# Store of x behind the first token weights, ScalarE's first copies in another order, two modulation uses later

## The diff under test

SP issues the four transfers of bv0 (and the wait on the two `wide` blocks ahead of them) before the store of x and the masks. ScalarE, after `first_norm`, splits only the first two pieces of bv0, takes lowrank0, waits for the store of x, takes the four tiles of bqk0 with no split between, then waits for the masks and goes on with bv0. The counts that TensorE waits for follow this order (`START_TAKEN`: lowrank0 first, then bqk0 0 to 3). The two modulation uses in lowrank0's slots are gone there; every step of the plan moves two places on, and the last two places are slots 0 and 1 of ak0's first tile. VectorE adds key_mask to the bands between aq0 and ak0 and no longer ahead of bv0.

```diff
@@ -400,6 +400,7 @@
         groups_before = {name: us[0].g0 for name, us in phase.items()}
 
         START_BANKS = {("bqk0", 0): 1, ("bqk0", 1): 3, ("bqk0", 2): 0, ("bqk0", 3): 6, ("lowrank0", 0): 2}
+        START_TAKEN = {("lowrank0", 0): 1, **{("bqk0", n): 2 + n for n in range(4)}}
         taken = {"act": 0, "dve": 0, "silu": 0}
         bank_user = {}
         tokens = 0
@@ -431,9 +432,10 @@
                         (u.out,) if (u.name, u.n) in START_BANKS else (2 * u.pair, 2 * u.pair + 1))
                 u.before.append(sorted({bank_user[key] for key in keys if key in bank_user}))
                 taken[by] += 1
-                u.free.append((by, taken[by]))
+                count = START_TAKEN.get((u.name, u.n), taken[by])
+                u.free.append((by, count))
                 for key in keys:
-                    bank_user[key] = (by, taken[by])
+                    bank_user[key] = (by, count)
         own_banks = [(tokens + i) % 4 for i in range(OWN_STEPS)]
         OWN_PRODS = taken["dve"]
 
@@ -548,8 +550,8 @@
         halves_at = {}
         half_plan = [("use", m) for m in range(KD)] + [("turn", 0)] + [("use", KD + m) for m in range(KD)] + [("turn", 1)]
         half_places = [(name, n, slot) for name, n, slots in (
-            ("lowrank0", 0, (0, 1)), ("bv0", 0, (1, 3, 5, 7)), ("bv0", 1, (1, 3, 5, 7)),
-            ("aq0", 0, (0, 1)), ("aq0", 1, (0, 1)), ("aq0", 2, (0, 1)), ("aq0", 3, (0, 1))) for slot in slots]
+            ("bv0", 0, (1, 3, 5, 7)), ("bv0", 1, (1, 3, 5, 7)),
+            ("aq0", 0, (0, 1)), ("aq0", 1, (0, 1)), ("aq0", 2, (0, 1)), ("aq0", 3, (0, 1)), ("ak0", 0, (0, 1))) for slot in slots]
         for (name, n, slot), step in zip(half_places, half_plan, strict=True):
             halves_at[phase[name][n].i, slot] = step
         more = [u.i for l, g in ((0, 0), (0, 1)) for u in phase[f"gu{l}{g}"] + phase[f"down{l}{g}"]][1:]
@@ -885,12 +887,12 @@
             for k in range(KD):
                 first_mod_columns(1, k)
             bqk_halves(1)
+            sp.wait_ge(mod_full, HALF_DONE + 2)
+            columns("bv0", src, 2048)
             sp.wait_ge(tr_free, KD)
             sp.dma_start(x_kept, x[:].rearrange("p k t -> p (k t)")).then_inc(x_spilled, 16)
             for dst, src_mask in masks:
                 sp.dma_start(dst, src_mask).then_inc(masks_loaded, 16)
-            sp.wait_ge(mod_full, HALF_DONE + 2)
-            columns("bv0", src, 2048)
             columns("aq0", src, 0)
             columns("ak0", src, 512)
             columns("bg0", src, 2560)
@@ -1611,8 +1613,6 @@
             start_units(0)
             turn_rows(1)
             start_units(1)
-            for slot in range(2):
-                half_steps(phase["lowrank0"][0], slot)
             token_units(phase["bv0"], mix)
             feature_units("aq0", mix=mix)
             feature_units("ak0", mix=mix)
@@ -2177,12 +2177,13 @@
                     run(phase[f"down0{g}"], squares_of(2) if g + 1 == FG else take_nothing)
 
             first_norm()
-            split_to(-1)
-
+            split_to(-1, 2)
+
+            take_low(phase["lowrank0"][0])
             act.wait_ge(x_spilled, 16)
             mix = mix_even()
-            run(phase["bqk0"], take_features(lambda n: z_b[:, n, :], lambda n: B_K ** -0.5 if n < 2 else 1.0))
-            run(phase["lowrank0"], take_low)
+            for u in phase["bqk0"]:
+                take_features(lambda n: z_b[:, n, :], lambda n: B_K ** -0.5 if n < 2 else 1.0)(u)
             act.wait_ge(masks_loaded, 16 * 3)
             run(phase["bv0"], take_tokens(lambda n, t: z_bv[:, n, t, :], scale=valid_cols), mix)
             run(phase["aq0"], take_features(lambda n: z_a[:, n, :], lambda n: A_QK ** -0.5 / SLOPES[n]), mix)
@@ -2970,10 +2971,10 @@
 
             first_norm()
             mix = mix_even()
+            run(phase["bv0"] + phase["aq0"], None, mix)
             dve.wait_ge(masks_loaded, 16 * 3)
             link(v.tensor_tensor(bands[:], bands[:], key_mask[:].unsqueeze(1).broadcast_to([P, TILES, T]), ALU.add))
-            run(phase["bqk0"] + phase["lowrank0"])
-            run(phase["bv0"] + phase["aq0"] + phase["ak0"] + phase["bg0"] + phase["av0"], None, mix)
+            run(phase["ak0"] + phase["bg0"] + phase["av0"], None, mix)
             run(phase["outb0"], residual(G1, 0), mix)
             run(phase["outa0"], residual(G1, 0, 1), mix, split_behind=True)
             norm(1, 0, 1)
```

## The program it belongs to

```
mod = silu(c) @ w_mod[i] + b_mod[i]                 # [6 * 1024], w_mod[i] is 1024 x 6144
sh1, sc1, g1, sh2, sc2, g2 = split(mod, 6)
h = rmsnorm(x, norm1_g[i]) * (1 + sc1) + sh1
# layer 0:
z = h @ w_in                                        # aq ak av bq bk bv bg blr
lg_f, lg_b = log_sigmoid(blr @ gk_w + gk_b) / 16    # the gates of the GLA, from blr ("low rank")
o = gla_forward(bq, bk, bv, lg_f) + gla_backward(bq, bk, bv, lg_b)
mix = concat(rmsnorm(diff_attention(aq, ak, av)), rmsnorm(o) * silu(bg)) @ w_out
x = x + g1 * mix
x = x + g2 * swiglu(rmsnorm(x, norm2_g[i]) * (1 + sc2) + sh2)
```

## Baseline

| | us |
|---|---|
| median of 3 runs | 1013.15 (1011.73 to 1019.77) |
| the profiled execution | 1022.63 |
| its span on the slowest core (core 3) | 1020.8 |
| spans of the eight cores | 997.1 to 1020.8 |
| TensorE busy on core 3 | 930.1 (91%) |
| VectorE, ScalarE, POOL busy | 649.3, 438.1, 103.3 |

### Profiler output for the unedited kernel

The page is one execution under the profiler, slowest core; times in us unless marked ns, Lnnn a source line. Parts: engine busy times, 40 slices in busy tenths (PEclk is TensorE's granted clock), DMA queues, the critical chain, the costliest instruction groups (busy, mean ns, idle before and its releaser), DMA issues.

```text
span 1020.8 us, 13131 instructions; the slowest of 8 cores (997.1 to 1020.8 us)
## 1 busy us (share of the span) xinstructions
PE 930.1 (91%) x4981; PEld 748.3 (73%) x4981; DVE 649.3 (64%) x1103; ACT 438.1 (43%) x741; POOL 103.3 (10%) x138
## 2 busy tenths in 40 slices
PE   4867889999989899998999999999998899979985
PEld 3546657888766787887888888888886788758863
DVE  3454533424777698877867786333779744579875
ACT  4335641323666453231223322222446544567763
POOL 3000000000000001111111111000009300100000
PEclk9998999999999999999999999999999989979998
DMA  8985662102011346776767774322330641699993
GB/s 261 295 252 173 171 230 83 43 22 104 22 42 32 112 126 188 228 224 194 216 209 226 213 228 142 89 83 78 83 126 16 183 153 37 212 299 304 298 300 137
DMA packets 158040, 164.14 MB, mean 161 GB/s; under 512 B 9761, under 2 KB 134882, under 8 KB 157722
## 3 DMA queue, kind: packets, MB, share of 16 engines
q1 hardware_dynamic: 146706, 117.49, 39.0%
q0 software_dynamic: 11264, 45.82, 14.5%
q10 hardware_dynamic: 8, 0.00, 0.0%
HBM read 160.63 MB, written 2.64 MB: 160 GB/s over the span
## 4 chain that ended last, share of the span: by engine, by line
PE 63%; DMA 12%; DVE 10%; ACT 5%; issue 4%; POOL 3%; SPq 3%; DVEq 0%; ACTq 0%
PE bank L1167 31%; PE bank L1129 9%; PE bank L1686 3%; PE bank L1231 3%; DMA raw<-in_even_w_in 3%; DMA late_raw<-in_w_mod 2%; SPq L851 2%; DVE late_acc L2326 2%; DVE w_lo L2289 2%; DMA half_raw<-in_w_mod 2%; ACT w_hi L1774 2%; PE bank L1705 1%; PE bank L1436 1%; DMA raw<-in_odd_w_in 1%; DMA piece_raw<-in_ffn_w_down 1%
## 5 line engine op out<-in xcount | busy, mean ns | idle before, releaser
L2289 DVE TENSOR_TENSOR w_lo<-raw,w_hi 128x1024 fp32r<-128x1024 f32 (+2 forms) x134 | 156.9, 1188 | 73.3 <-ACT w_hi L1774 73.2
L1774 ACT ACTIVATE w_hi<-raw 128x1024 fp32r<-128x1024 f32 (+2 forms) x136 | 131.2, 987 | 107.3 <-DMA raw<-in_ffn_w_gu 64.3
L1167 PE MATMUL bank<-hs_hi,w_hi 128*128 128x512 f32 x416 | 165.1, 397 | 2.1 <-DVE hs_lo L2506 2.1
L1167 PE MATMUL bank<-hs_lo,w_hi 128*128 128x512 f32 x416 | 162.1, 390 | 0.0
L1167 PE MATMUL bank<-hs_hi,w_lo 128*128 128x512 f32 x416 | 161.9, 389 | 0.0
L1129 PE MATMUL bank<-w_hi,hs_hi 128*128 128x256 f32 x320 | 100.7, 315 | 11.5 <-ACT z_b L1846 11.0
L1167 PEld LDWEIGHTS bank<-hs_hi,w_hi 128*128 128x128 f32 x416 | 78.1, 188 | 24.0 <-issue 4.5
L1129 PE MATMUL bank<-w_lo,hs_hi 128*128 128x256 f32 x320 | 94.0, 294 | 0.0
L1129 PE MATMUL bank<-w_hi,hs_lo 128*128 128x256 f32 x320 | 93.7, 293 | 0.0
L1167 PEld LDWEIGHTS bank<-hs_hi,w_lo 128*128 128x128 f32 x416 | 78.1, 188 | 16.6
L1167 PEld LDWEIGHTS bank<-hs_lo,w_hi 128*128 128x128 f32 x416 | 78.2, 188 | 15.0
(11 more groups left out here) (398 smaller groups left out, 1657.9 us busy)
## 6 DMA issues: line engine op xcount, KB each, us to landing
late_raw<-in_w_mod POOLq DMA_DIRECT2D x56, 512.0 KB, 5.2
raw<-in_ffn_w_gu SPq DMA_DIRECT2D x88, 256.0 KB, 3.9
piece_raw<-in_ffn_w_gu SPq DMA_DIRECT2D x88, 256.0 KB, 9.2
half_raw<-in_w_mod POOLq DMA_DIRECT2D x16, 768.0 KB, 7.5
piece_raw<-in_ffn_w_down SPq DMA_DIRECT2D x22, 512.0 KB, 9.7
wide<-in_w_mod SPq DMA_DIRECT2D x16, 512.0 KB, 11.4
raw<-in_ffn_w_down SPq DMA_DIRECT2D x32, 256.0 KB, 4.6
raw<-in_even_w_in SPq DMA_DIRECT2D x24, 256.0 KB, 9.2
```

The lines of the kernel that those rows point to most:

```text
L1167: last = mm(out_of(u), wk[a], operand(o, k), start=(k == 0 and n == 0), stop=(k == u.ks - 1 and n == 2))
L1774: fn(hi, r, ACT.Copy).then_inc(hi_ready, 1)
L2289: v.tensor_tensor(lo, r, hi.bitcast(F32), ALU.subtract).then_inc(lo_ready, 1)
```

## Expected

TensorE's chain was the bound, with an 11.04 us pause before bv0, then the gate chain behind aq0's landing. Core 3: 7.1 - 0.8 = 6.3 us; six tenths, 3.8, off 1013.15 gives 1009.4 us; range 1001 to 1016.

## Measured

Run time stayed within half a per cent, down by 0.46%.

The kernel after takes 1011.1 us, the kernel before 1015.2 (medians of 20 runs each): ratio 0.9954, 95% 0.9934 to 0.9975, so 4.7 us faster. On the 1013.15 us that the forecast started from this is 1008.5; the forecast was 1009.4.

What follows compares the result with a forecast made beforehand.

Steps and rivals of the forecast that it cites:

- the third pair: Third pair of gate matmuls on TensorE, waiting for the first kd copy: core 3 from 115.91 to 108.8, gaining 7.1 us.
- TensorE would not keep its lead: TensorE alone would gain 12.1 us, but the gate chain depends on aq0's landing, so it waits up to 9.4 us.
- the rival of slower loads: Half_raw loads become the bound, each of eight uses in aq0 and ak0 waiting 1.8 us: 1020 us, chance 0.09.
- Nothing gained: Rival: the later store delays half_raw loads by 6.7 us, starving aq0 until the same 84 us: 1013 us, chance 0.17.
- bv0's start: First tile of bv0 on TensorE, after ScalarE's third bqk0 copy: 70.2 instead of 82.03, 11.8 us earlier.
- The slow first tile: bv0's first tile on TensorE, after a pause cut to 2.3 us, takes 3.07 instead of 4.98 us: 1.9 gained.
- Core 1: The fastest core: marker gains 2.8 us, less 0.8 for a use and 1.9 for a new slow stretch, about 0.
- marker: The third pair of gate matmuls (L1335), used to time the gate chain: 108.8 on core 3, 106.1 on core 1.
- six tenths: The median run's slowest core ends six tenths from core 1's to core 3's end, so 6.3 us counts as 3.8.
- all loads follow the uses by two, on POOL's queue as before: Half_raw loads after the moved uses: third issued at 74.1, fourth near 78, counted as traffic beside aq0.
- the 82.0: Start of aq0's last split, from 4.46 MB at 313 GB/s and an 18% share for SP: 82.0 instead of 85.28.
- The queue's rule: DMA engines alternate queues packet by packet, so long packets win: aq0 near 83, gaining 5 us; by bytes near 79, some 9.

## Looking back

### Why the prediction came out, step by step

**Confirmed.** The store landed at 63.9 (64.6 said), POOL's first load at 64.46 (65.2), the last mask at 52.68 + 12.4 = 65.1 (67.6). The last split of aq0 on core 3 began at 82.36 (82.0), L2641 at 86.24 (85.9), the third pair at 108.04 (108.8), the states at 153.0 (153.5 to 154.5). That TensorE would not keep its lead, and would wait for kd_tok instead, is in the row of 4.38 us; 9.4 were said at most, and TensorE came at 103.7 and not at 99.4, since bv0 began 2.5 us later and its first tile stayed slow. Core 3 gained 7.3 us at the states (6.3 said). The bands' add costs nothing, and the rival of slower loads did not come: 1.9 us of waits for half_raw. "Nothing gained" is excluded by the interval.

**bv0's start, 70.2 said, 72.68 measured.** ScalarE's terms were right (low 0.59, four copies 2.01, a pause of 2.11 where 2.3 was said), but the start tiles ended 2.6 us later than before. Of these 1.05 were there already when their wait for the first split ended (TensorE on core 3, before and after):

```profile
53.97 0.47 PE L1231 MATMUL bank<-hs_hi,w_hi 128*128 128x512 f32 x1 [2.86 <-DVE w_lo L2271]
...
55.02 0.47 PE L1233 MATMUL bank<-hs_hi,w_hi 128*128 128x512 f32 x1 [2.86 <-DVE w_lo L2272]
```

Where that 1.05 comes from isn't settled. The other 1.5 go with a lower granted clock from 54 to 62 us. The column after ScalarE's and POOL's busy time is the clock:

```profile
54.00:58.00 4.00, 2.98 (x10) 2.46 (x11) 3.96 (x8) 3.49 (x5) 0.00 (x0) 0.80 1.16 390
58.00:62.00 4.00, 4.00 (x15) 2.74 (x15) 3.79 (x5) 0.00 (x0) 0.00 (x0) 0.77 0.98 287
...
74.00:77.00 3.00, 3.00 (x16) 3.00 (x16) 2.37 (x3) 2.05 (x3) 0.00 (x0) 0.52 1.03 286
...
108.00:112.00 4.00, 3.96 (x11) 2.49 (x12) 3.06 (x4) 1.13 (x3) 0.00 (x0) 0.50 0.00 0
```

In the kernel before it was 1.00 in both of the first two stretches, behind the same wait of 2.9 us for the first split; five other cores of the kernel before had a clock of 0.57 to 0.71 from 54 to 58, so such a stretch is not new with the change.

**The slow first tile, 1.9 us said to be gained, was not.** From 72.68 to the use at 77.23 bv0's first tile took 4.55 us (4.91 before by the same measure, from 82.03 to a use at 86.94), with the clock at 0.52 from 74 to 77, near the lower level (1.2 of 2.4 GHz). On six of eight cores the tile was that slow, behind a pause of 2.11 us. It cost nothing in the end, as TensorE waited later anyhow. The other slow stretch, behind the wait for kd_tok, came as said: 0.50 from 108 to 112.

**Core 1, 0 said, 2.7 us measured.** Its last split of aq0 came at 78.51 instead of 82.11. I had put all its times 2.7 us ahead of core 3's and its marker at 106.1. The marker came at 104.21, 1.9 us sooner, and from there to the states it took 2.0 us more than before, where 2.7 were said. Core 7, the other early core, gained 3.3 us. Over the eight cores the states came 4.3 us earlier. That 3.8 came near the 4.7 of the ratio is partly luck: six tenths of the measured 7.3 and four tenths of 2.7 would be 5.5, so a share of core 1 that was too low made up for a weight of core 3 that was too high.

**Where the gain sits was wrong.** I priced the uses' move as a cost of 1.6 us on TensorE and 0.8 behind the marker, and the loads ahead of the store as the way to 11.8 us. Measured by the mean span, SP's order costs 1.9 us alone and 2.4 beside ScalarE's (4.5 less 2.1), and nothing that can be told once the uses have moved (+0.4 and +0.1). ScalarE's order costs 2.1 alone and 2.6 beside SP's, and gains 1.4 and 1.7 beside the uses. The uses' move brings 3.4 us alone and 9.2 on top of both orders (4.5 + 4.7). The step that failed is "all loads follow the uses by two, on POOL's queue as before": I did follow the third and fourth load, at 74.1 and 78, but counted them as load on aq0, and never asked where they stood before (69.09 and 71.31) and that moving them is itself the gain. They came at 78.41 and 83.32, as bv0 and its first tile were late. By my own sum aq0 should then have landed before 82.0; it did not, and its first issue at 67.84 instead of 65.26 may be the reason. So the 82.36 agrees with the 82.0 partly by two misses that cancel, and the working of the 82.0 is loose besides: the fourth load is put near 78 and then near 79.5, and the 0.23 MB of the 4.46 that are left at 79.5 would take 4.2 us at 18% of 313 GB/s, so 83.7 and not 82.7.

**The queue's rule.** In the earlier trace rows 137 packets of POOL's queue stand beside 341 of SP's, 2.5 to 1, and the bytes are 4.5 to 1 the other way. The Trainium skill (DMA: Bandwidth & Descriptors, Queues, rings and completion order) has each engine take turns packet by packet. The direction agrees, as the queue with the long packets got the bytes. The counts are not one to one, and no row shows whether a packet that the trace counts is one turn. The sum of 82.0 rested on the measured share of 18%.

**What stays open.** That the third and fourth load are the whole effect of the uses' move is read from the timelines and not isolated: the kernel before with those two loads held and the uses in place was not tried. A rival stands beside it, as the move also puts the turns two places later. In the two kernels with ScalarE's order and the uses in their old place, TensorE waits 1.6 to 7.1 us for the first half_rows on all eight cores, between the second and the third pair; before, six cores wait 0.3 to 1.9 us, and with the uses moved none. For the uses alone this can't be most of it: 3.9 of the 4.5 us at the third pair stand already at the second, ahead of the turn. For the 9.2 on top of both orders it is a part that was not separated. Nor is it settled whether ScalarE's order, 1.4 to 1.7 us by intervals that overlap, adds to the uses' move at all.

### What to carry to other kernels

A small instruction that frees a buffer starts a transfer, and where it stands in an engine's order is when that transfer is issued. Here two modulation uses of 0.8 us each decided whether 1.5 MB ran beside the weights that a whole chain waited for. Moved behind the first tile, with the steps behind them, they gave most of the change, with the pause ahead of bv0 still there; that the two loads are the reason is what the timelines say, not what a run isolates. Before moving loads forward, list what each moved step triggers, before and after, and look at the queues in the stretch where the critical weights travel. And a pause of 11 us that is removed is worth only what the next chain leaves: here 9.35 us at bv0 became 7.3 us on the worst core and 4 to 5 in the time.

### What the runs showed of the hardware

A pause of 2.11 us stood ahead of a slow first tile on six cores of eight, and of one at full speed on the two others. The same wait of 2.9 us in the start tiles stood ahead of a clock of 1.00 on core 3 before and of 0.80 and 0.77 after. The same program, on other data per core, has cores 16 us apart in one execution (992.7 to 1008.8), which is more than three times the effect studied. Where the slowest core's ratio and the traces disagreed, the mean over cores went with the traces.

In 66 to 70 us of the kernel with ScalarE's order and the uses (core 3), SP's queue got a tenth of the bytes beside POOL's loads:

```profile
q0 software_dynamic: 192, 1.07, 85.7%
q1 hardware_dynamic: 151, 0.13, 12.6%
```
